# An input load, its transposes and its splits in two halves of the features, with the sum of squares in the middle of the second weight tile

## The chip, the cores and the metric

The kernel is one launch on the 8 cores of one Trainium2 chip. The cores don't talk to each other: each runs the same program on its own window of the prompt and on one of the 8 sample sequences. The metric is the device time in microseconds (us) of the slowest core; a median of several runs is compared.

## The reference, cut to what matters

A decoder step of two layers. Only its first stage is touched by the change: an RMS norm of the input and the first projection of the attention layer.

```
hp = rmsnorm(xp, norm_mix[0])     # x * rsqrt(mean(x*x) + eps) * g
hs = rmsnorm(xs, norm_mix[0])
d  = h @ attn_w_down[0]           # (tokens, 1024) @ (1024, 512 + 256 + 32)
cq  = rmsnorm(d[:, :512], ...)    # then queries, keys, attention, a ConvFFN,
ckv = rmsnorm(d[:, 512:768], ...) # a recurrent layer, a second ConvFFN
```

Each core holds 512 prompt tokens (T = 520 with its 8 sample tokens) of 1024 features in fp32.

## The kernel before

The five engines have programs written out by hand, and semaphores tie them together: nothing reorders the work. Every list below is the order on one engine.

Tokens lie across columns and features across partitions: `xT` is 128 partitions x 8 feature chunks x 520 tokens. The input comes with tokens on partitions, so TensorE turns it (`transpose_inputs`, L425) into PSUM and another engine copies it to `xT` (`x_kept`, L445). Block i of the input (0 to 3: 128 prompt tokens each, 4: the 8 sample tokens) is one DMA (`load_x`, L393, L395) of 4 KB rows. SyncE (SP) issues blocks 0, 2 and 4, ScalarE 1 and 3 and the small parameter rows (L399), which are turned too (L417) and kept in `rpar` (L481): the norm's gain is a column of it.

fp32 products are made of three products of the fp32r kind. Every operand is split into a high part (a rounded copy) and a low part (what is left). For x times its gain, `norm_high` (ScalarE, L324) writes the high part of one chunk (128x520), and `norm_chunk_dve` (VectorE, L336) the low part, after it. For a weight tile (128x1024, eight chunks of 128x128), `split_hi` (ScalarE, L233) and then `split_lo` (GpSimd, L258) do the same; tile 0's low part is written in four quarters (GpSimd, L2731). `tile_product` (TensorE, L264, L265, L267) then runs 48 matmuls of 260 columns for a tile: 8 chunks x two token halves x three products. Tile 0 goes chunk by chunk as the chunks of x come ready (`first_ready` waits on the low parts of weight and x). Other tiles run one token half after the other, 24 matmuls each, and wait for the whole low weight (`w_lo`) ahead of the first.

The norm's factor is a number per token and is applied after the product, when a tile is taken out of PSUM (`down_evacuate`, L654). It is made on the side: ScalarE squares a block along its features and adds up (`input_square`, L457), VectorE makes a diagonal of each sum (L491), TensorE spreads it over the partitions by ones times diagonal (`input_sums`, L434), and ScalarE takes Ln and Exp (`input_root`, L471 to L474). No tile leaves PSUM before that, and tile t+2 reuses the banks of tile t.

The order around the change:

- ScalarE: squares of blocks 0 and 1, copy of block 1, square of block 2, `split_hi` of tile 0; `norm_high` of the eight chunks with `split_hi` of tile 1 after chunk 4; squares of blocks 3 and 4; the root; then `down_act`, whose first steps are `split_hi` of tile 2, the square of tile 0's result, `split_hi` of tile 3.
- VectorE: copies of blocks 0 and 2, `rpar`, blocks 4 and 3 (block 3 in two halves of the chunks); eight `norm_chunk_dve`; five diagonals; the evacuations.
- TensorE: transposes of blocks 0, 1, 2, the parameter rows, 4, 3; tile 0; `input_sums`; tile 1; tiles 2, 3, 4, ...
- GpSimd: low parts of tiles 0, 1, 2, ... as they come.

Of the kernel before, what the change touches and what calls it, by code (L numbers as in the profile page):

```python
# [15 lines left out]
ALU = mybir.AluOpType  # L16
ACT = mybir.ActivationFunctionType
# [112 lines left out]
def build(nc, I, O):  # L130
    with ExitStack() as ctx:
# [141 lines left out]
        def acc(p):  # L273
            return [ps[:, 2 * p, 0:HT], ps[:, 2 * p + 1, 0:HT]]

        def tile_product(pe, t, a, xh, xl, it=0, at=0, kn=8, ready=None, part=None):

            if t:
                pe.wait_ge(w_lo, t + 1 + 4 * it)
            if a >= 2:  # L280
                pe.wait_ge(acc_free[a % 2], a // 2 + 2 * it)
            wh = whi[:, t % RING, :].rearrange("p (k n) -> p k n", n=P)
            wl = wlo[:, t % RING, :].rearrange("p (k n) -> p k n", n=P)
            both = ready or kn < 8 or part
            for h in (slice(0, 2),) if both else (slice(0, 1), slice(1, 2)):
                for k in part or range(kn):
                    if ready:
                        ready(k)
                    mm = product(pe, acc(a % 2)[h], wh[:, at + k, :], wl[:, at + k, :],
                                 halves(xh[:, k, :])[h], halves(xl[:, k, :])[h], k == 0, k == kn - 1)  # L290
            return mm
# [98 lines left out]
        def load_x(sp, i):  # L390

            if i < 4:
                sp.dma_start(xin[:, i, :], I["x_prompt"][i * P:(i + 1) * P, :]).then_inc(s_x[i], 16)  # L393
            else:
                sp.dma_start(xin[0:TN, 4, :], I["x_sample"]).then_inc(s_x[4], 16)  # L395

        def load_rows(act):

# [10 lines left out]
        def transpose_inputs(pe):  # L409

            pe.wait_ge(s_id, 16)
            for i in X_ORDER:
                n = P if i < 4 else TN
                if i == ROWS_AT:
# [5 lines left out]
                pe.wait_ge(s_x[i], 16)  # L420
                if i == 3:
                    pe.wait_ge(xt_ev, 1)
                for c in range(DC):
                    at = XT_BANK[i] * 512 + c * n
                    mm = pe.transpose(ps[:, at // 512, at % 512:at % 512 + n], xin[0:n, i, c * P:(c + 1) * P],  # L425
                                      ident[0:n, 0:n])
                mm.then_inc(xt_ps, 1)
# [10 lines left out]
        def x_kept(eng, copy, i, s_kept):  # L438

            n, b = P if i < 4 else TN, XT_BANK[i]  # L440
            eng.wait_ge(xt_ps, X_ORDER.index(i) + 1)
            src = ps[:, b:b + 2, :].rearrange("p a (c t) -> p (a c) t", t=P) if i < 4 else \
                ps[:, b, 0:DC * TN].rearrange("p (c t) -> p c t", t=TN)
            for c in (slice(0, HALF), slice(HALF, DC)) if i == X_ORDER[-1] else (slice(0, DC),):
                copy(xT[:, c, i * P:i * P + n], src[:, c, :]).then_inc(s_kept, 1)  # L445

        def x_all_kept(eng, last_half=True):

            eng.wait_ge(xt_ev, X_BY_DVE if last_half else X_BY_DVE - 1)
            eng.wait_ge(xt_act, 1)  # L450

        def input_square(act, i):
            n = P if i < 4 else TN
            act.wait_ge(s_x[i], 16)
            if i:
                act.wait_ge(x_sq, i)
            act.activation(sqrow[0:n, :], xin[0:n, i, :], ACT.Square,  # L457
                           accum_out=cols[0:n, 20 + i:21 + i]).then_inc(x_sq, 1)

        def input_squares(act):  # L460

            for i in range(2):
                input_square(act, i)
            x_kept(act, act.copy, X_BY_ACT, xt_act)
            input_square(act, 2)
            split_hi(act, 0)

        def input_root(act):

# [3 lines left out]
            act.wait_ge(n_ln, 1)  # L473
            act.activation(rs[0], rs[0], ACT.Exp, scale=-0.5).then_inc(n_rs, 1)  # L474

        def keep_inputs(dve):

            for i in X_ORDER:
                if i == ROWS_AT:
                    dve.wait_ge(rp_ps, 1)  # L480
                    dve.tensor_copy(rpar[:].rearrange("p a b -> p (a b)"), ps[:, 4, 0:DC * R_ALL]).then_inc(rp_ev, 1)  # L481
                if i != X_BY_ACT:
                    x_kept(dve, dve.tensor_copy, i, xt_ev)
            dve.wait_ge(rp_ev, 1)
            x_all_kept(dve)
            for c in range(DC):
                norm_chunk_dve(dve, 0, c)
            for i in range(len(X_ORDER)):
# [83 lines left out]
        def down_pe(pe):  # L572

            pe.wait_ge(rp_ev, 1)
            x_all_kept(pe)
            for t in range(7):
                if t == KR:
                    rope_tile_product(pe).then_inc(w_used, 1)
                else:
                    tile_product(pe, t, t, xn_hi, xn_lo, ready=first_ready(pe) if t == 0 else None).then_inc(w_used, 1)  # L580
                if t == 0:
                    input_sums(pe)
                if t == 1:
                    pe.wait_ge(n_ln, 1)
                if t == 4:
                    down_sum(pe, 3)
# [2170 lines left out]

        @block.scalar
        def _(act):
            load_x(act, 1)  # L2760
            load_rows(act)
            load_x(act, 3)
            act.preload_act_table_set("natural_log_exp_and_others")
            input_squares(act)
            act.wait_ge(rp_ev, 1)
            for c in range(DC):
# [12 lines left out]
            prompt_act(act)  # L2779
            sample_act(act)  # L2780
            proj_act(act, WO0, 1, WO0 + 3)
            ffn_act(act, 0, FFN0, 1, 2)
            rec_act(act)
            own_norm_act(act)
            states_act(act)
            own_ffn_act(act)

        @block.vector
        def _(dve):
            ch = Chain(dve, d_ch)  # L2790
            keep_inputs(dve)
# [12 lines left out]
            own_lo(dve, 0)  # L2804
            own_out_dve(dve, ch)
            own_ffn_dve(dve, ch)
# [126 lines left out]
```

## Time and profile before

| what | value |
|---|---|
| median of 3 runs | 1010.46 us (1010.23 to 1012.83) |
| the profiled execution | 1009.46 us |
| its span on the slowest core (core 1) | 1007.6 us; the other cores 998.4 to 1005.6 us |
| TensorE matmul busy | 957.2 us, 95% of the span |
| VectorE, ScalarE, GpSimd busy | 62%, 46%, 36% |
| HBM read | 108.58 MB |

The stage of the change is the first 35 us of the span. "Start us" counts from the first instruction of the core. In a chain of waits each step is what released the next one. A matmul's record is longer than its pitch, as matmuls overlap; so the pace of TensorE is read from starts.

### The profile page before, as it was taken

The numbers are of one execution on the slowest core, as the hardware profiler recorded it, in microseconds if no ns is written. First come the engines' busy times: TensorE is split into PE (matmuls) and PEld (weight loads), VectorE is DVE, ScalarE is ACT, GpSimd is POOL, SyncE is SP. The second block draws the span as 40 slices with busy tenths as digits, with TensorE's granted clock in tenths as the row PEclk, the third lists the DMA queues.
The fourth block names the chain that finished last, engine by engine and source line by source line (L and its number), as shares of the span: only waits on it lengthen the run. The fifth ranks groups of instructions, "written<-read, shape, count | busy, mean of one in ns | idle before, by whom it ended". The sixth has DMA issues, their size and how long they took to land.

```text
span 1007.6 us, 17283 instructions; the slowest of 8 cores (998.4 to 1007.6 us)
## 1 busy us (share of the span) xinstructions
PE 957.2 (95%) x6912; PEld 846.6 (84%) x6912; DVE 625.3 (62%) x1140; ACT 460.1 (46%) x826; POOL 362.7 (36%) x297
## 2 busy tenths in 40 slices
PE   4998998989999999999999999999999999989997
PEld 4988885555798999999999999999999998446664
DVE  4257866777455448876126663156762478789996
ACT  5354626666564343222112221122224478769884
POOL 2541535500265084443433434334435733200000
PEclk9998989999999999999999999999999999999999
DMA  7241321100001143444333332323323660979980
GB/s 208 62 87 49 97 60 43 41 8 1 1 1 44 41 113 116 126 147 137 88 101 85 95 95 85 104 85 88 101 85 92 176 193 1 309 244 319 332 299 16
DMA packets 142164, 110.21 MB, mean 109 GB/s; under 512 B 21510, under 2 KB 120526, under 8 KB 142071
## 3 DMA queue, kind: packets, MB, share of 16 engines
q1 hardware_dynamic: 140484, 105.63, 35.4%
q0 software_dynamic: 1280, 2.36, 0.8%
q10 hardware_dynamic: 320, 1.11, 0.4%
q8 instruction: 55, 0.90, 0.4%
q14 instruction: 25, 0.20, 0.1%
HBM read 108.58 MB, written 0.51 MB: 108 GB/s over the span
## 4 chain that ended last, share of the span: by engine, by line
PE 78%; DVE 10%; ACT 6%; issue 3%; DMA 1%; POOL 1%; another core or an unknown queue 1%; DVEq 0%; SPq 0%; ACTq 0%; POOLq 0%
PE ps L264 18%; PE ps L267 17%; PE ps L265 17%; PE ps L2411 3%; PE ps L2413 3%; PE ps L2412 3%; PE ps L1121 2%; PE ps L296 2%; PE ps L1355 2%; PE ps L1357 2%; PE ps L1356 2%; PE ps L1148 2%; PE ps L1137 1%; DVE cols L1225 1%; DMA arena<-in_x_prompt 1%
## 5 line engine op out<-in xcount | busy, mean ns | idle before, releaser
L264 PE MATMUL ps<-split,whi 128*128 128x260 f32 x1600 | 451.0, 286 | 12.8 <-DVE wlo L258 3.8
L265 PE MATMUL ps<-split,whi 128*128 128x260 f32 x1600 | 446.9, 283 | 0.0
L267 PE MATMUL ps<-split,wlo 128*128 128x260 f32 x1600 | 428.1, 283 | 0.0
L258 POOL TENSOR_TENSOR wlo<-raw,whi 128x1024 fp32r<-128x1024 f32 x92 | 225.0, 2447 | 261.0 <-ACT whi L233 261.0
L264 PEld LDWEIGHTS ps<-split,whi 128*128 128x128 f32 x1600 | 302.8, 189 | 16.0 <-issue 8.3
L265 PEld LDWEIGHTS ps<-split,whi 128*128 128x128 f32 x1600 | 303.0, 189 | 0.2
L267 PEld LDWEIGHTS ps<-split,wlo 128*128 128x128 f32 x1600 | 292.3, 189 | 0.0
L233 ACT CAST whi<-raw 128x1024 fp32r<-128x1024 f32 x98 | 102.1, 1042 | 165.8 <-DMA raw<-in_ffn_w_up 106.9
L371 DVE TENSOR_TENSOR xT<-xT,ps 128x520 f32<-128x520 f32 x24 | 16.7, 696 | 99.7 <-PE ps L267 99.7
L1850 ACT ACTIVATE arena<-arena 128x522 f32<-128x522 f32 x24 | 15.4, 642 | 117.0 <-DVE arena L1908 117.0
L2404 DVE TENSOR_TENSOR split<-arena,hi_ring 128x1024 fp32r<-128x1024 f32 x56 | 64.8, 1219 | 0.1
L2397 ACT CAST hi_ring<-arena 128x1024 fp32r<-128x1024 f32 x56 | 54.9, 1042 | 0.0
L1225 DVE TENSOR_REDUCE cols<-ps 128x1 f32<-128x128 f32 (+1 forms) x64 | 31.1, 485 | 31.6 <-PE ps L1123 25.9
L1121 PE MATMUL ps<-arena 97*128 97x128 f32 (+3 forms) x128 | 48.7, 465 | 0.0
L1920 DVE TENSOR_TENSOR arena<-arena,work 128x520 f32<-128x520 f32 x24 | 41.7, 1735 | 0.8
L324 ACT ACTIVATE split<-xT,rpar 128x520 fp32r<-128x520 f32 x24 | 16.9, 726 | 52.8 <-DVE xT L371 30.7
L2411 PE MATMUL ps<-hi_ring,own_split 128*74 128x512 f32 x96 | 38.3, 399 | 0.5 <-DVE own_split L2480 0.4
L346 POOL TENSOR_TENSOR work<-work 128x520 f32<-128x520 f32 x14 | 20.9, 1495 | 47.5 <-ACT work L331 47.4
L2413 PE MATMUL ps<-hi_ring,own_split 128*74 128x512 f32 x96 | 37.7, 393 | 0.0
L1783 DVE TENSOR_TENSOR arena<-ps,work 128x260 f32<-128x260 f32 x32 | 13.7, 429 | 37.3 <-PE ps L267 37.1
L1607 DVE TENSOR_REDUCE ssq<-arena 128x16 f32<-128x1024 f32 x16 | 19.5, 1220 | 26.6 <-ACT arena L1467 26.6
L1914 DVE TENSOR_TENSOR arena<-arena,ps 128x260 f32<-128x260 f32 x24 | 10.2, 426 | 39.9 <-PE ps L267 37.1
(372 smaller groups left out, 1645.7 us busy)
## 6 DMA issues: line engine op xcount, KB each, us to landing
raw<-in_ffn_w_up SPq DMA_DIRECT2D x48, 512.0 KB, 4.0
arena<-in_ffn_w_up SPq DMA_DIRECT2D x10, 2048.0 KB, 22.4
raw<-in_ffn_w_down SPq DMA_DIRECT2D x24, 512.0 KB, 3.6
arena<-in_ffn_w_down SPq DMA_DIRECT2D x4, 2048.0 KB, 23.5
raw<-in_attn_w_o SPq DMA_DIRECT2D x8, 512.0 KB, 4.0
raw<-in_rec_w_in SPq DMA_DIRECT2D x8, 512.0 KB, 5.6
raw<-in_attn_w_down SPq DMA_DIRECT2D x6, 512.0 KB, 8.9
raw<-in_attn_w_uq SPq DMA_DIRECT2D x48, 64.0 KB, 2.6
```

What stands on the lines that cost most here:

```text
L233: act.copy(whi[:, t % RING, :], raw[:, t % RING, :]).then_inc(w_hi, 1)
L258: pool.tensor_tensor(wlo[:, t % RING, :], raw[:, t % RING, :], f32(whi[:, t % RING, :]), ALU.subtract).then_inc(w_lo, 1)
L264: pe.matmul(o, wh, a, start=first, stop=False)
L265: pe.matmul(o, wh, b, start=False, stop=False)
L267: mm = pe.matmul(o, wl, a, start=False, stop=last)
L1121: pe.matmul(ps[:, S_BANK[u % 3], 0:n], qc[0:97, h, qb * P:(qb + 1) * P], kcat[0:97, h % 4, 0:n], start=True, stop=False)
L1225: dve.tensor_reduce(cols[:, u % 4:u % 4 + 1], ps[:, S_BANK[u % 3], 0:n], AX.X, ALU.max, negate=True)\
L1920: ch(dve.tensor_tensor(hf[:, j, :], hf[:, j, :], rs[0], ALU.mult))
L2397: act.copy(hi, src).then_inc(w_hi, 1)
L2404: dve.tensor_tensor(lo, src, f32(hi), ALU.subtract).then_inc(own_low, 1)
L2411: pe.matmul(out, xh, wh, start=first, stop=False)
L2413: return pe.matmul(out, xl, wh, start=False, stop=last)
```

## The change

The input is loaded, turned and split by halves of its features. A DMA now brings two token blocks (g = 0: blocks 0 and 1, g = 1: blocks 2 and 3) of one half of the features (h = 0 or 1), in runs of 2 KB: as many bytes as a block had. SyncE issues (0,0), the sample and (1,0); ScalarE (0,1), the rows and (1,1). TensorE turns half 0 of the four blocks, the rows, the sample, then half 1. ScalarE copies blocks 1 and 3 of half 0, VectorE blocks 0 and 2; in half 1 ScalarE takes 0 and 2, VectorE 1 and 3.

`norm_high` and `norm_chunk_dve` of chunks 0 to 3 stand right behind the copies of half 0; then come the copies of half 1, then chunks 4 to 7. All four squares of the prompt now follow the splits on ScalarE; the sample's square goes to VectorE as a product and a reduction. `input_sums` moves from between tiles 0 and 1 to the middle of tile 1, between its two token halves. `split_hi` of tile 1 stays behind chunk 4, the root stays behind the squares, and `down_act` behind the root. The diff, cut to its core:

```diff
-        def tile_product(pe, t, a, xh, xl, it=0, at=0, kn=8, ready=None, part=None):
+        def tile_product(pe, t, a, xh, xl, it=0, at=0, kn=8, ready=None, part=None, between=None):
...
             for h in (slice(0, 2),) if both else (slice(0, 1), slice(1, 2)):
+                if between and h.start:
+                    between(pe)
...
-        XT_BANK = [0, 2, 6, 0, 5]
-        X_ORDER, ROWS_AT = [0, 1, 2, 4, 3], 4
-        X_BY_ACT, X_BY_DVE = 1, 5
+        X_HALF = D // 2
+        XT_BANK = [[0, 1, 2, 3], [5, 6, 7, 3]]
+        X_BY_ACT, X_BY_DVE = [[1, 3], [0, 2]], 5
+        sample_sq = area(A_CKV, D)
+        def load_x(sp, h, g):
+            c = slice(h * X_HALF, (h + 1) * X_HALF)
+            sp.dma_start(xin[:, 2 * g:2 * g + 2, c],
+                         I["x_prompt"][2 * g * P:2 * (g + 1) * P, c].rearrange("(i p) n -> p i n", p=P))\
+              .then_inc(s_x[2 * h + g], 16)
...
+            for h in range(2):
+                for i in range(4):
+                    if i % 2 == 0:
+                        pe.wait_ge(s_x[2 * h + i // 2], 16)
+                    if h == 1 and i == 3:
+                        pe.wait_ge(xt_act, 2)
+                    for c in range(HALF):
+                        at = h * X_HALF + c * P
+                        mm = pe.transpose(ps[:, XT_BANK[h][i], c * P:(c + 1) * P], xin[:, i, at:at + P], ident)
+                    mm.then_inc(xt_ps, 1)
+                if h == 0:
...
+        def x_half_kept(eng, h):
+            eng.wait_ge(xt_ev, (3, 5)[h])
+            eng.wait_ge(xt_act, (2, 4)[h])
...
-        def keep_inputs(dve):
+        def keep_inputs(dve, ch):
+            for i in (0, 2):
+                x_kept(dve, dve.tensor_copy, 0, i, xt_ev)
+            dve.wait_ge(rp_ps, 1)
+            dve.wait_ge(xt_ps, 5)
...
+            x_half_kept(dve, 0)
+            for c in range(HALF):
                 norm_chunk_dve(dve, 0, c)
-            for i in range(len(X_ORDER)):
+            for i in (1, 3):
+                x_kept(dve, dve.tensor_copy, 1, i, xt_ev)
+            x_half_kept(dve, 1)
+            for c in range(HALF, DC):
+                norm_chunk_dve(dve, 0, c)
+            ch(dve.tensor_tensor(sample_sq[0:TN, :], xin[0:TN, 4, :], xin[0:TN, 4, :], ALU.mult))
+            ch(dve.tensor_reduce(cols[0:TN, 24:25], sample_sq[0:TN, :], AX.X, ALU.add))
+            for i in range(5):
                 n = P if i < 4 else TN
-                dve.wait_ge(x_sq, i + 1)
+                if i < 4:
+                    dve.wait_ge(x_sq, i + 1)
                 dve.tensor_scalar(diag[0:n, i, 0:n], ident[0:n, 0:n], cols[0:n, 20 + i:21 + i], None,
...
-            x_all_kept(pe)
+            x_half_kept(pe, 0)
             for t in range(7):
                 if t == KR:
                     rope_tile_product(pe).then_inc(w_used, 1)
+                elif t == 1:
+                    tile_product(pe, t, t, xn_hi, xn_lo, between=input_sums).then_inc(w_used, 1)
                 else:
...
-                if t == 0:
-                    input_sums(pe)
...
-            for i in (0, 2, 4):
-                load_x(sp, i)
+            load_x(sp, 0, 0)
+            load_sample(sp)
+            load_x(sp, 1, 0)
...
-            load_x(act, 1)
+            load_x(act, 0, 1)
             load_rows(act)
-            load_x(act, 3)
+            load_x(act, 1, 1)
             act.preload_act_table_set("natural_log_exp_and_others")
-            input_squares(act)
+            for i in X_BY_ACT[0]:
+                x_kept(act, act.copy, 0, i, xt_act)
+            split_hi(act, 0)
             act.wait_ge(rp_ev, 1)
-            for c in range(DC):
-                if c % HALF == 0:
-                    x_all_kept(act, c > 0)
+            x_half_kept(act, 0)
+            for c in range(HALF):
                 norm_high(act, 0, c)
-                if c == 4:
+            for i in X_BY_ACT[1]:
+                x_kept(act, act.copy, 1, i, xt_act)
+            x_half_kept(act, 1)
+            for c in range(HALF, DC):
+                norm_high(act, 0, c)
+                if c == HALF:
                     split_hi(act, 1)
-            for i in range(3, len(X_ORDER)):
+            for i in range(4):
                 input_square(act, i)
             input_root(act)
             down_act(act)
```

## Rows read from the trace of the kernel before

**Rows 1.** The page: busy time by engine; time stands behind the name.
```profile
PE 957.2 (95%) x6912; PEld 846.6 (84%) x6912; DVE 625.3 (62%) x1140; ACT 460.1 (46%) x826; POOL 362.7 (36%) x297
```

**Rows 2.** Chain of waits in order of time, core 1: start us, us, what.
```profile
1.21 8.23 DMA arena<-in_x_prompt
9.58 5.02 PE ps L425 x24
...
18.37 6.79 DVE split L336 x6
...
27.69 1.21 PE ps L434 x10
...
52.16 0.71 DVE arena L654
```

**Rows 3.** ScalarE in order of time: start us, us, work, count, idle before.
```profile
15.22 1.03 ACT L233 CAST whi<-raw 128x1024 fp32r<-128x1024 f32 x1
17.52 3.21 ACT L324 ACTIVATE split<-xT,rpar 128x520 fp32r<-128x520 f32 x5 [1.26 <-issue]
23.44 1.04 ACT L457 ACTIVATE work<-arena 128x1024 f32<-128x1024 f32 x1
24.66 1.06 ACT L457 ACTIVATE work<-arena 8x1024 f32<-8x1024 f32 x1
28.93 0.60 ACT L471 ACTIVATE work<-ps 128x512 f32<-128x512 f32 x1 [3.12 <-PE ps L434]
30.17 1.04 ACT L233 CAST whi<-raw 128x1024 fp32r<-128x1024 f32 x1
```

**Rows 4.** VectorE in order of time, the same columns.
```profile
16.74 1.29 DVE L445 COPY xT<-ps 128x512 f32<-128x512 f32 x2 [0.55 <-PE ps L425]
22.32 2.83 DVE L336 SCALAR_TENSOR_TENSOR split<-xT,rpar,split 128x520 fp32r<-128x520 f32 x1
25.74 0.75 DVE L336 SCALAR_TENSOR_TENSOR split<-xT,rpar,split 128x520 fp32r<-128x520 f32 x1
26.41 1.00 DVE L491 TENSOR_SCALAR work<-cst,cols 128x128 f32<-128x128 f32 x5
34.88 0.70 DVE L654 TENSOR_TENSOR arena<-ps,work 128x520 f32<-128x520 f32 x1 [3.89 <-PE ps L267]
```

**Rows 5.** GpSimd in order of time, the same columns.
```profile
16.33 2.77 POOL L2731 TENSOR_TENSOR wlo<-raw,whi 128x256 fp32r<-128x256 f32 x4 [15.89 <-ACT whi L233]
21.74 2.86 POOL L258 TENSOR_TENSOR wlo<-raw,whi 128x1024 fp32r<-128x1024 f32 x1 [2.64 <-ACT whi L233]
31.28 2.40 POOL L258 TENSOR_TENSOR wlo<-raw,whi 128x1024 fp32r<-128x1024 f32 x1 [6.69 <-ACT whi L233]
```

**Rows 6.** TensorE: weight loads of transposes, first matmuls of tiles 0 and 1.
```profile
9.55 3.27 PEld L425 LDWEIGHTS ps<-cst,arena 128*128 128x128 f32 x16 [9.55 <-issue]
13.15 1.21 PEld L425 LDWEIGHTS ps<-cst,arena 128*128 128x128 f32 x8 [0.33 <-DMA arena<-in_x_prompt]
...
19.80 0.36 PE L264 MATMUL ps<-split,whi 128*128 128x260 f32 x1 [3.10 <-DVE split L336]
...
28.82 0.39 PE L264 MATMUL ps<-split,whi 128*128 128x260 f32 x1
```

**Rows 7.** Stretches: busy us and count by engine, granted clock, DMA share, GB/s; the last on core 3.
```profile
9.00:12.00 3.00, 2.42 (x12) 2.45 (x13) 0.45 (x1) 2.30 (x4) 0.00 (x0) 1.00 0.99 327
13.00:16.00 3.00, 3.00 (x30) 2.67 (x29) 1.37 (x3) 2.74 (x4) 0.00 (x0) 1.00 1.08 306
21.00:24.00 3.00, 3.00 (x16) 3.00 (x16) 3.00 (x3) 3.00 (x5) 2.26 (x1) 0.50 0.12 26
30.00:33.00 3.00, 3.00 (x27) 3.00 (x26) 0.70 (x1) 2.68 (x4) 1.72 (x1) 1.00 0.35 102
...
18.50:25.00 6.50, 5.23 (x24) 5.26 (x25) 5.65 (x7) 6.50 (x11) 2.92 (x2) 0.50 0.51 138
```

**Rows 8.** The page's costliest groups: a reduction on VectorE (mean ns behind busy us).
```profile
L1607 DVE TENSOR_REDUCE ssq<-arena 128x16 f32<-128x1024 f32 x16 | 19.5, 1220 | 26.6 <-ACT arena L1467 26.6
```

More of the change, by code:

```diff
@@ L385, in build, with load_sample @@
         diag = work[:, 3 * T:3 * T + 5 * P].rearrange("p (a b) -> p a b", a=5)
-        XT_BANK = [0, 2, 6, 0, 5]
-        X_ORDER, ROWS_AT = [0, 1, 2, 4, 3], 4
-        X_BY_ACT, X_BY_DVE = 1, 5
[L390 to L395, printed above, removed]
+        X_HALF = D // 2
[7 more added lines that the diff above has]
+              .then_inc(s_x[2 * h + g], 16)
+        def load_sample(sp):
+            sp.dma_start(xin[0:TN, 4, :], I["x_sample"]).then_inc(s_x[4], 16)
         def load_rows(act):
@@ L411, in transpose_inputs @@
             pe.wait_ge(s_id, 16)
-            for i in X_ORDER:
-                n = P if i < 4 else TN
-                if i == ROWS_AT:
+            for h in range(2):
[9 more added lines that the diff above has]
+                if h == 0:
                     pe.wait_ge(s_nat, 16)
@@ L419, in transpose_inputs @@
                     mm.then_inc(rp_ps, 1)
-                pe.wait_ge(s_x[i], 16)
-                if i == 3:
-                    pe.wait_ge(xt_ev, 1)
-                for c in range(DC):
[L424 to L427, printed above, removed]
+                    pe.wait_ge(s_x[4], 16)
+                    for c in range(DC):
+                        at = DC * R_ALL + c * TN
+                        mm = pe.transpose(ps[:, 4, at:at + TN], xin[0:TN, 4, c * P:(c + 1) * P], ident[0:TN, 0:TN])
+                    mm.then_inc(xt_ps, 1)
         def input_sums(pe):
-            for i in range(len(X_ORDER)):
+            for i in range(5):
                 n = P if i < 4 else TN
@@ L436, in input_sums, with x_kept @@
             mm.then_inc(n_ss, 1)
[L438 to L450, printed above, removed]
+        def x_kept(eng, copy, h, i, s_kept):
+            eng.wait_ge(xt_ps, 5 * h + i + 1)
+            copy(xT[:, h * HALF:(h + 1) * HALF, i * P:(i + 1) * P],
+                 ps[:, XT_BANK[h][i], :].rearrange("p (c t) -> p c t", t=P)).then_inc(s_kept, 1)
+        def x_half_kept(eng, h):
+            eng.wait_ge(xt_ev, (3, 5)[h])
+            eng.wait_ge(xt_act, (2, 4)[h])
         def input_square(act, i):
-            n = P if i < 4 else TN
-            act.wait_ge(s_x[i], 16)
+            act.wait_ge(s_x[i // 2], 16)
+            act.wait_ge(s_x[2 + i // 2], 16)
             if i:
                 act.wait_ge(x_sq, i)
[L457 to L466, printed above, removed]
+            act.activation(sqrow, xin[:, i, :], ACT.Square, accum_out=cols[:, 20 + i:21 + i]).then_inc(x_sq, 1)
         def input_root(act):
@@ L474, in input_root @@
             act.activation(rs[0], rs[0], ACT.Exp, scale=-0.5).then_inc(n_rs, 1)
-        def keep_inputs(dve):
[L478 to L483, printed above, removed]
+        def keep_inputs(dve, ch):
[3 more added lines that the diff above has]
+            dve.wait_ge(xt_ps, 5)
+            dve.tensor_copy(rpar[:].rearrange("p a b -> p (a b)"), ps[:, 4, 0:DC * R_ALL]).then_inc(rp_ev, 1)
+            dve.tensor_copy(xT[:, :, TP:T], ps[:, 4, DC * R_ALL:DC * (R_ALL + TN)].rearrange("p (c t) -> p c t", t=TN))\
+               .then_inc(xt_ev, 1)
             dve.wait_ge(rp_ev, 1)
-            x_all_kept(dve)
-            for c in range(DC):
+            x_half_kept(dve, 0)
+            for c in range(HALF):
                 norm_chunk_dve(dve, 0, c)
-            for i in range(len(X_ORDER)):
+            for i in (1, 3):
[5 more added lines that the diff above has]
+            ch(dve.tensor_reduce(cols[0:TN, 24:25], sample_sq[0:TN, :], AX.X, ALU.add))
+            for i in range(5):
                 n = P if i < 4 else TN
-                dve.wait_ge(x_sq, i + 1)
+                if i < 4:
+                    dve.wait_ge(x_sq, i + 1)
                 dve.tensor_scalar(diag[0:n, i, 0:n], ident[0:n, 0:n], cols[0:n, 20 + i:21 + i], None,
@@ L2759, in _ @@
         def _(act):
-            load_x(act, 1)
+            load_x(act, 0, 1)
             load_rows(act)
-            load_x(act, 3)
+            load_x(act, 1, 1)
             act.preload_act_table_set("natural_log_exp_and_others")
-            input_squares(act)
+            for i in X_BY_ACT[0]:
+                x_kept(act, act.copy, 0, i, xt_act)
+            split_hi(act, 0)
             act.wait_ge(rp_ev, 1)
-            for c in range(DC):
-                if c % HALF == 0:
-                    x_all_kept(act, c > 0)
+            x_half_kept(act, 0)
+            for c in range(HALF):
                 norm_high(act, 0, c)
-                if c == 4:
+            for i in X_BY_ACT[1]:
[4 more added lines that the diff above has]
+                if c == HALF:
                     split_hi(act, 1)
-            for i in range(3, len(X_ORDER)):
+            for i in range(4):
                 input_square(act, i)
@@ L2790, in _ @@
             ch = Chain(dve, d_ch)
-            keep_inputs(dve)
+            keep_inputs(dve, ch)
             down_dve(dve)
```

## The prediction

> **What bounds the kernel now.** I read the busy shares first: TensorE has 95% of the span [rows 1], so what counts is where TensorE waits, or stands still, and on what. Then the chain of waits in order of time [rows 2]: in the first 28 us it is the input's DMA (to 9.44 us), the transposes, VectorE's low parts of x (L336, 6.79 us of the chain) and only then TensorE again, with the ten small matmuls of the sums in it. From tile 1 on it is matmuls to 52 us. So the stage of the change is bound by VectorE until tile 0 ends at about 27.4 us, and by TensorE after that. Third, the order on each engine [rows 3 to 6], as it shows what ended last at each step; fourth, the stretches with the granted clock [rows 7].
>
> Three things in these rows carry the argument.
>
> First, GpSimd's weight split and VectorE's x split keep each other out. A low part of x takes 0.75 us, at a pitch of 0.67: two of them fill 25.15 to 26.49 [rows 4]. The one that starts at 22.32 takes 2.83 us, because tile 1's low weight runs on GpSimd from 21.74 to 24.60 [rows 4, 5]; it ends 0.55 us behind it. Copies out of PSUM take 0.645 us each beside GpSimd's quarters [rows 4, 5], so they aren't held.
>
> Second, TensorE's clock fell behind its wait for VectorE. From 21 to 24 us the granted clock is 0.50 (1.2 of 2.4 GHz) and 16 matmuls are counted, from 30 to 33 us it is 1.00 and 27 are counted; on core 3 the low stretch lasts 6.5 us [rows 7]. In this kernel it cost core 1 nothing, as VectorE was later still.
>
> Third, tile 2 had 0.9 us to spare. The sums end at 28.90 [rows 2], the root runs from 28.93, then comes the high part of tile 2 (30.17, 1.04 us) [rows 3] and its low part (31.28 to 33.68) [rows 5]. Tile 1 starts at 28.82 [rows 6] and ends at about 34.6 (its evacuation starts at 34.88 [rows 4]). From the end of the sums to a usable tile 2 it is therefore 33.68 - 28.90 = 4.8 us; a whole tile covered it.
>
> **The change part by part.** All times are of core 1.
>
> *Loads.* A DMA has 512 KB as before, with the same bytes ahead of it on either queue, and the DMA engines are full (share 0.99 and 1.08) [rows 7]. So (0,0) lands at 9.44, where block 0 did, and half 1 at about 13.1, where TensorE waited for block 2 [rows 2, 6]. The sample's issue now stands ahead of (1,0) on SP: 1 us or so, hidden behind a backlog that lasts until 13 us. Runs of 2 KB for 4 KB: weights come in runs of 512 bytes, and in the stretch in which they flow the rate is 306 GB/s against 327 with x [rows 7]; I take zero, and at the worst those 6% on the 7 us for 2 MB, 0.4 us. The Trainium skill, in "DMA: Bandwidth & Descriptors", section "Why small descriptors are slow (HBM only)", gives each packet a fixed cost of some three cycles beside one per 32 bytes: 67 cycles for 2 KB against 131 for 4 KB, by my estimate 2% on the input, 0.15 us, which the sum would then have more.
>
> *Transposes.* The same 48. Sixteen take 3.27 us from 9.55 [rows 6], so half 0 is in PSUM at about 13.1; the rows and the sample take some 1.3 us, and 16 more at 0.15 us (1.21 / 8 [rows 6]) end at 16.6. `rpar` and the sample are copied by 14.8. No cost on the path, no gain either: the end is that of before.
>
> *Squares off ScalarE's front.* ScalarE has the high part of weight 0 before it as soon as block 3's copy is done (13.75) and the weight has landed. Before, that cast started at 15.22 right behind other work [rows 3], so the landing is between 13.1 and 15.2; I take 14.4, in the middle, and the cast ends at 15.3. The first high part of x follows at 15.3 instead of 17.52 [rows 3]. That is the gain: 1 us for GpSimd (15.4 for 16.33), 2 us for VectorE.
>
> *What eats it.* From 15.4 on GpSimd's four quarters (2.77 us) and four low parts of x (4 x 0.67) take turns: from 16.33 to the fourth low part, at 21.7, it was 5.3 us before; now it is 20.6. Then two copies of half 1 stand in VectorE's order, 1.3 us [rows 4]: 21.9. ScalarE waits for them and needs 0.75 us for the high part of chunk 4, then does the high part of tile 1, 1.0 us: 23.6. GpSimd's low part of tile 1 runs to 26.1 (2.40 uncontended [rows 5]) and is again ahead of chunk 5 on VectorE, as chunk 5's high part comes 0.65 us behind that cast. Chunks 5, 6 and 7 end at 26.65, 27.3 and 28.0; before, the last ended at 26.49. Tile 0 ends 1.5 us later.
>
> *Sums in the middle of tile 1.* Nothing is removed from TensorE: the ten matmuls move, 1.4 us with them [rows 2, 6]. Half a tile (2.9 us) now hides what makes them. ScalarE's last high part ends at 25.5 and four squares of 1.22 us (23.44 to 24.66 [rows 3]) at 30.4; VectorE ends at 28.0, then the sample's product and reduction, 1.2 us each by the nearest row [rows 8] (the sample's square cost ScalarE as much as a block's [rows 3], so 8 partitions are no cheaper), and five diagonals, 1.0 us [rows 4]: 31.6. TensorE arrives at 28.9 + 2.9 = 31.8. Covered by 0.2 us; without that cover each microsecond lands on the path.
>
> *The root and tile 2.* `down_act` is unchanged: the cast of tile 2 is queued behind the root on ScalarE, GpSimd's low part behind the cast, tile 2 behind that. It still takes 4.8 us from the end of the sums, while only half a tile, 2.9 us, is left to run. TensorE waits 1.9 us, where it had 0.9 to spare. Tile 3 is no issue: its low part follows at once and has all of tile 2.
>
> Sum at full clock: 1.5 + 1.9 = 3.4 us later at the start of tile 2.
>
> *The clock.* TensorE has 48 matmuls for tile 0 between 17.5 and 28.9 us, at 0.12 each 5.8 us of work, with a hole of 2 us for the copies and one of 2.4 us behind the tile 1 split. The wait ahead of tile 0 before was 3.1 us [rows 6], and a stretch at 0.50 followed that lasted at least 3 us here and 6.5 on core 3 [rows 7]. I expect 0.50 when chunk 5 starts, at 26.85. From there on TensorE sets the pace. By the counts, 16 against 27 in 3 us, a microsecond at 0.50 loses 0.4; by the two levels 0.5; I take 0.45. Of a low stretch as long as those, 2 to 5.5 us can lie behind 26.85: 0.9 to 2.5 us, and I take 4 us of it, 1.8. The bounds of this term are 0 and 2.5.
>
> In all 3.4 + 1.8 = 5.2 us. From tile 2 the chain runs on through TensorE to 52 us and then in steps that follow one another [rows 2]; no load waits for the clock on the wall, so the delay stays. The profiled execution took 1009.46 us (span 1007.6): 1014.7. It stands 1.0 below the median, 1010.46: 1015.7.
>
> **The rivals.**
>
> *The clock stays up.* For it: TensorE works on four chunks, on and off, from 17.5. Against: one wait of 3.1 us was enough before. 3.4 us: 1013.9.
>
> *It falls twice.* The new wait for tile 2, 1.9 us, brings a second low stretch; 3 us or a little more of it, as at 21 us, is worth 1.7 at the most. For it: the same holes that I count on. Against: the work around it is dense. 6.9 us: 1017.4.
>
> *Not slower: the early start wins.* If VectorE gets ahead of GpSimd, so that the four low parts run straight behind their high parts (to 18.8), the copies end at 20.1, chunk 4's high part at 20.8, tile 1's at 21.8, and the last chunk, never held, at 23.9; tile 0 ends at 24.8, 2.6 us early, and the 1.9 us wait leaves a gain of 0.7: 1009.8. It decides from 1.9 us on: tile 0 has to end by 25.5. Against it: the 2.83 us record, and the order on ScalarE, which puts the tile 1 split ahead of chunk 5. A real gain would need the wait for tile 2 gone as well, and nothing in the diff shortens root, cast and low part.
>
> *The sums wait.* If VectorE's two sample instructions or the squares are 1 to 2 us slower than their rows, the sums slip by as much: up to 2 us on top of 3.4. With the low clock this hides, as the first half of tile 1 gets longer. It is inside the range.
>
> **How the numbers follow.** Clock falls once (1015.7): 0.50. Clock stays up (1013.9): 0.24. Falls twice (1017.4): 0.18. Early start wins (1009.8): 0.05. Something else that shows no loss: 0.03. The two steps on which 3.4 us rest have bounds: w0's landing, -0.6 to +0.8; loads, to +0.4; the turns of GpSimd and VectorE, -0.8 (copies beside quarters) to +0.3. So 1.9 to 4.9 with a full clock, and up to 8.1 with it low twice, the rest in the middle and the first stretch at its bound of 2.5 (3.4 + 2.5 + 1.7 = 7.6) and half a microsecond of the loads and the cast's landing. Range 1012.2 to 1018.6. A measurement of this kernel can tell 0.3%, 3.0 us, from no change. Of the case without a fall about a third lies under it, 0.08, and a little of the forecast, 0.03; with the early start and half of the last case that makes 0.17. Faster by more: 0.02. Slower by more: 0.81.
>
> **What the profile after would show.** First high part of x near 15.3; four low parts done near 20.6; a low part of about 2.9 us for chunk 5 beside tile 1's split; tile 0's end near 28.9 (30.7 with the low clock); a stretch at 0.50 behind 24 us; the sums without a wait in tile 1; and a wait of TensorE of about 1.9 us for GpSimd at tile 2, which is the step I am surest of. Wrong would be: tile 0 ending before 27.4, or tile 2 starting without that wait.

## The result and the profile after

The changed kernel took 1017.22 us (median) against 1010.46: 6.8 us more. The ratio of the runs is 1.0074, with a 95% interval of 1.0043 to 1.0106, so between 4 and 11 us of loss; the forecast was 5.2 us, 1015.7. The ratio leaves out one execution of the changed kernel (1099.80 us), in which a whole die ran at a lower clock. The profiled execution took 1015.81 us, with a span of 1014.0 us on core 2.

The slowest core is another one than before, so the comparison needs a measure that takes in all eight. This table has the mean over the cores of the start (or end) of one record each, in us from the span's start, read from the timeline of each core. "t1 to t4" is the time from the evacuation of tile 1 to that of tile 4; behind tile 4 the chain of waits goes on in steps that follow one another.

| kernel | first transpose | first high part of x | last low part ends | root starts | tile 1 out | tile 4 out | t1 to t4 |
|---|---|---|---|---|---|---|---|
| before | 8.84 | 17.15 | 25.87 | 28.61 | 34.58 | 51.85 | 17.28 |
| after | 10.01 | 15.81 | 28.17 | 35.33 | 38.40 | 59.05 | 20.65 |

So TensorE is 7.2 us later when tile 4 leaves PSUM. The end of the kernel moves by about as much (6.8 us between the medians, 8.5 in the mean span of the cores in the two profiled executions), so the loss was made in the first 60 us. It has three parts: the last low part of x ends 2.3 us later; from there to the end of tile 1 it is 10.23 us instead of 8.71, 1.5 more; from tile 1 to tile 4 it is 3.4 more.

The chain of waits of the changed kernel, core 2, in order of time (start us, us, what):

```profile
3.07 12.37 DMA raw<-in_attn_w_down
15.47 0.87 ACT whi L233
...
21.53 1.21 DVE xT L452 x2
22.80 0.60 issue
23.40 1.03 ACT whi L233
24.43 0.64 ACT split L326
25.09 2.35 DVE split L338
27.58 0.56 PE ps L264
...
34.62 1.21 PE ps L445 x10
35.82 0.32 PE ps L264
38.88 1.79 issue
40.68 0.36 PE ps L264
```

Where [rows 2] began with the input's DMA, the chain now begins with the DMA of tile 0's weights. Where it had six low parts of x in one piece, it now goes through the copies of half 1 on VectorE, a weight cast and a high part of x on ScalarE, and a single low part of 2.35 us, the one of chunk 5. Behind tile 1 stands a wait of 1.79 us. The lines that answer to [rows 3 to 5], first ScalarE, then VectorE, then GpSimd, on core 2 (start us, us, work, count, idle before):

```profile
15.47 1.05 ACT L233 CAST whi<-raw 128x1024 fp32r<-128x1024 f32 x1 [0.17 <-DMA raw<-in_attn_w_down]
16.42 2.58 ACT L326 ACTIVATE split<-xT,rpar 128x520 fp32r<-128x520 f32 x4
...
22.77 0.73 ACT L326 ACTIVATE split<-xT,rpar 128x520 fp32r<-128x520 f32 x1 [2.82 <-DVE xT L452]
23.40 1.03 ACT L233 CAST whi<-raw 128x1024 fp32r<-128x1024 f32 x1
...
35.86 0.60 ACT L472 ACTIVATE work<-ps 128x512 f32<-128x512 f32 x1 [4.73 <-PE ps L445]
...
37.10 1.03 ACT L233 CAST whi<-raw 128x1024 fp32r<-128x1024 f32 x1
```

```profile
17.28 4.26 DVE L338 SCALAR_TENSOR_TENSOR split<-xT,rpar,split 128x520 fp32r<-128x520 f32 x4 [0.98 <-ACT split L326]
21.46 1.28 DVE L452 COPY xT<-ps 128x512 f32<-128x512 f32 x2
23.63 0.76 DVE L338 SCALAR_TENSOR_TENSOR split<-xT,rpar,split 128x520 fp32r<-128x520 f32 x1 [0.89 <-ACT split L326]
25.09 3.68 DVE L338 SCALAR_TENSOR_TENSOR split<-xT,rpar,split 128x520 fp32r<-128x520 f32 x3 [0.71 <-ACT split L326]
...
31.18 1.00 DVE L501 TENSOR_SCALAR work<-cst,cols 128x128 f32<-128x128 f32 x5
```

```profile
16.60 3.71 POOL L2742 TENSOR_TENSOR wlo<-raw,whi 128x256 fp32r<-128x256 f32 x4 [16.15 <-ACT whi L233]
24.51 2.36 POOL L258 TENSOR_TENSOR wlo<-raw,whi 128x1024 fp32r<-128x1024 f32 x1 [4.20 <-ACT whi L233]
38.21 4.71 POOL L258 TENSOR_TENSOR wlo<-raw,whi 128x1024 fp32r<-128x1024 f32 x2 [11.34 <-ACT whi L233]
```

The four quarters stretch from 2.77 to 3.71 us, as VectorE now takes turns with them; the four low parts take 4.26. ScalarE idles for 2.82 us until half 1 is copied, and only then casts tile 1, so that GpSimd starts its low part at 24.51, just ahead of chunk 5. Tile 2's low part starts at 38.21, while tile 1's last matmul starts at 38.60, and TensorE stands still for it. The stretches of core 2 with the granted clock (the third number from the right), which answer to [rows 7]:

```profile
24.00:28.00 4.00, 1.91 (x8) 1.67 (x9) 3.29 (x3) 3.89 (x7) 2.36 (x1) 0.59 0.00 0
28.00:32.00 4.00, 4.00 (x22) 4.00 (x22) 3.93 (x9) 2.90 (x6) 0.00 (x0) 0.56 0.01 4
36.00:40.00 4.00, 2.88 (x24) 2.67 (x23) 1.78 (x3) 3.92 (x7) 1.79 (x1) 1.00 0.00 1
40.00:44.00 4.00, 3.32 (x19) 3.35 (x20) 4.00 (x4) 1.23 (x2) 4.00 (x3) 0.72 0.48 130
```

There are two stretches of low clock: one while tile 0 ends and tile 1 begins, and one behind the wait for tile 2. Seven of the eight cores have the second one and take 20.82 to 20.87 us from tile 1 to tile 4. Core 1 doesn't have it and takes 19.32. Before, it was 17.28 on each. That splits the 3.4 us: the wait is 19.32 - 17.28 = 2.04 us, the second stretch 1.53 us on seven of eight, 1.3 in the mean.

### The profile page after: what moved, and what is told of

Read it like the earlier page. It is cut to its first block, busy times and chain, and to the rows that moved or that the text cites. A ratio compares the mean times of both kernels' runs of the same rounds, so it can differ in the third digit from the quotient of the medians.

```text
span 1014.0 us, 17288 instructions; the slowest of 8 cores (1008.1 to 1014.0 us)
## 1 busy us (share of the span) xinstructions
PE 961.0 (95%) x6912; PEld 850.8 (84%) x6912; DVE 639.6 (63%) x1142; ACT 460.2 (45%) x827; POOL 364.2 (36%) x297
## 4 chain that ended last, share of the span: by engine, by line
PE 80%; DVE 10%; ACT 4%; issue 3%; DMA 2%; POOL 1%; SPq 0%; DVEq 0%; ACTq 0%; POOLq 0%
PE ps L264 18%; PE ps L267 17%; PE ps L265 17%; PE ps L2421 3%; PE ps L2422 3%; PE ps L2423 3%; PE ps L1131 2%; PE ps L298 2%; PE ps L1158 2%; PE ps L1365 2%; PE ps L1367 2%; PE ps L1366 2%; PE ps L1147 1%; PE ps L2063 1%; DMA raw<-in_attn_w_down 1%
## 5 line engine op out<-in xcount | busy, mean ns | idle before, releaser
L1930 DVE TENSOR_TENSOR arena<-arena,work 128x520 f32<-128x520 f32 x24 | 39.4, 1644 | 0.8
L338 DVE SCALAR_TENSOR_TENSOR split<-xT,rpar,split 128x520 fp32r<-128x520 f32 x24 | 24.1, 1021 | 16.5 <-ACT split L326 16.5
```

What stands on the lines that cost most here:

```text
L1930: ch(dve.tensor_tensor(hf[:, j, :], hf[:, j, :], rs[0], ALU.mult))
```

## The experiments

My theory was that the loss sits in three places of TensorE's path: GpSimd's low part of tile 1 ahead of chunk 5, the low clock behind that hole, and the wait for tile 2's low part with a second low clock behind it. The rivals put it elsewhere: in the loads, in VectorE's order of copies, in the late squares. The kernel before was run beside each group of experiments, and their ratios are to it: it took 1008.34 us in the median beside the first four, 1009.74 beside the sums in the middle and the reordered loads. By time alone the first three can't be told from the changed kernel, as their intervals overlap with its own; their parts are read from one profiled execution each. The means over the cores, with the columns of the table above:

| kernel | first transpose | first high part of x | last low part ends | root starts | tile 1 out | tile 4 out | t1 to t4 |
|---|---|---|---|---|---|---|---|
| tile 2's cast ahead of the root | 9.68 | 15.72 | 27.69 | 35.33 | 38.40 | 55.68 | 17.28 |
| sums between the tiles (6 cores) | 10.25 | 16.20 | 28.20 | 32.90 | 38.99 | 56.27 | 17.28 |
| tile 1's cast early | 10.00 | 15.97 | 25.79 | 31.90 | 34.97 | 55.43 | 20.45 |
| both casts early | 10.22 | 16.05 | 25.80 | 31.15 | 34.22 | 51.50 | 17.28 |
| before, sums in the middle | 8.61 | 16.56 | 25.59 | 31.04 | 34.10 | 54.56 | 20.46 |
| before, runs of 2 KB | 8.92 | 18.22 | 26.90 | 29.65 | 35.62 | 52.89 | 17.28 |
| after, one block a DMA | 9.86 | 15.66 | 27.89 | 34.78 | 37.85 | 58.69 | 20.84 |
| both casts early, loads reordered | 7.53 | 13.78 | 24.51 | 29.86 | 32.92 | 50.20 | 17.28 |

### Tile 2's cast ahead of the root

```diff
             for i in range(4):
                 input_square(act, i)
+            split_hi(act, 2)
             input_root(act)
...
-                if t + LEAD != KR:
+                if t and t + LEAD != KR:
                     split_hi(act, t + LEAD)
```

> The changed kernel, but ScalarE makes the high part of tile 2 ahead of the root, not behind it. Theory (the wait for tile 2's low weight and the second clock stretch behind it are about half of the loss): GpSimd starts tile 2's low part near 32 us instead of 38.2 on core 2, TensorE no longer waits at tile 2 (1.8 us), the low-clock stretch between 40 and 48 us is gone on the seven cores that have it (worth about 1.5 us), and tile 4's evacuation starts about 3.3 us earlier than the changed kernel's 58.0 to 59.8 us; time about 1014. Rival (the loss lies ahead of tile 1, in loads, copies and low parts, and the clock falls for other reasons): tile 4's evacuation moves by 1.8 us at the most, a stretch of low clock after 36 us stays, time 1015.5 or more.

Measured: 1013.60 us, ratio to before 1.0057 (1.0028 to 1.0086). ScalarE and GpSimd on core 2:

```profile
30.02 1.03 ACT L233 CAST whi<-raw 128x1024 fp32r<-128x1024 f32 x1
```

```profile
31.13 2.37 POOL L258 TENSOR_TENSOR wlo<-raw,whi 128x1024 fp32r<-128x1024 f32 x1 [5.27 <-ACT whi L233]
```

and the stretches of core 2 behind tile 1:

```profile
36.00:40.00 4.00, 4.00 (x35) 4.00 (x35) 1.79 (x4) 3.08 (x6) 0.40 (x1) 1.00 0.00 1
40.00:44.00 4.00, 4.00 (x36) 4.00 (x35) 4.00 (x4) 1.23 (x2) 4.00 (x3) 1.00 0.52 130
```

TensorE is busy through both stretches at a clock of 1.00. All eight cores take 17.28 us from tile 1 to tile 4, as before, and tile 4 leaves 3.4 us earlier than in the changed kernel. So the late cast is the cause of the wait, and without the wait no core has the second stretch. The root itself starts at the same 35.33: it was the place of the cast that cost, not the root.

### The sums between tiles 0 and 1 again

```diff
-                elif t == 1:
-                    tile_product(pe, t, t, xn_hi, xn_lo, between=input_sums).then_inc(w_used, 1)
...
+                if t == 0:
+                    input_sums(pe)
```

> The changed kernel, but the sums stand between tiles 0 and 1 again, as before. Theory: TensorE waits up to 0.8 us for the diagonals behind tile 0 (they end at 32.2 on core 2, tile 0 near 31.5), but a whole tile then covers root, cast and low part, so the wait at tile 2 and the second low-clock stretch go: tile 4's evacuation about 2.7 us earlier than in the changed kernel, time about 1014.5. Rival (the middle of tile 1 is the better place, as the squares are late): the sums wait for 2 us or more behind tile 0 and tile 4's evacuation doesn't move, time 1017.

Measured: 1013.36 us, ratio 1.0036 (1.0009 to 1.0064). The table leaves out the cores 0 and 1, whose granted clock was 0.81 from 40 us on in this execution. On the other six tile 4 leaves 3.0 us earlier than on the same six of the changed kernel (59.23), and t1 to t4 is 17.28. TensorE's ten matmuls of the sums, on core 2 and then on core 7:

```profile
30.10 1.68 PE L445 MATMUL ps<-work,cst 128*128 128x128 f32 x10
```

```profile
30.29 2.60 PE L445 MATMUL ps<-work,cst 128*128 128x128 f32 x10 [0.87 <-DVE work L501]
```

In the trace of before they took 1.37 us. On core 2 they wait for nothing; they take longer because the granted clock is still 0.50 from 30 to 30.5 us and 0.82 in the half microsecond behind. On core 7 they wait 0.87 us for the first diagonal, on core 3 0.24, on the other four of the six not at all. So the old place costs little even with squares this late, far less than the middle of tile 1 costs as long as the cast of tile 2 stays behind the root; how much it would cost with TensorE at full clock ahead of it isn't shown.

### Tile 1's cast early

```diff
             for i in X_BY_ACT[1]:
                 x_kept(act, act.copy, 1, i, xt_act)
+            split_hi(act, 1)
             x_half_kept(act, 1)
             for c in range(HALF, DC):
                 norm_high(act, 0, c)
-                if c == HALF:
-                    split_hi(act, 1)
```

> The changed kernel, but ScalarE makes the high part of tile 1 while it waits for half 1's copies, ahead of chunk 4. Theory (tile 1's low part on GpSimd holds chunk 5 on VectorE): GpSimd's low part runs at about 21.5 to 23.9, beside copies out of PSUM, no low part of x takes more than 1 us behind chunk 4, the last ends near 26.4 instead of 28.8 on core 2, and the sums end 2.4 to 3.4 us earlier; the wait at tile 2 (1.8 us) and the second low-clock stretch stay; time about 1014. Rival (VectorE's order of copies and low parts sets tile 0's end, not GpSimd): the last low part ends within 0.7 us of the changed kernel's 28.8, time 1016.5.

Measured: 1013.76 us, ratio 1.0045 (1.0018 to 1.0071). VectorE and then GpSimd on core 2:

```profile
19.98 1.27 DVE L452 COPY xT<-ps 128x512 f32<-128x512 f32 x2
22.15 2.77 DVE L338 SCALAR_TENSOR_TENSOR split<-xT,rpar,split 128x520 fp32r<-128x520 f32 x4 [0.89 <-ACT split L326]
```

```profile
19.92 2.36 POOL L258 TENSOR_TENSOR wlo<-raw,whi 128x1024 fp32r<-128x1024 f32 x1 [1.09 <-ACT whi L233]
```

GpSimd works from 19.92 to 22.28, beside VectorE's copies out of PSUM, which keep their 0.64 us each. The four low parts of half 1 then take 2.77 us together; before the edit the last three alone took 3.68. Over the cores the last low part ends 2.4 us earlier and the root starts 3.4 us earlier. The further microsecond is the clock: on four cores the root follows the last low part by 5.3 to 5.4 us, on four by 6.9, where the changed kernel has 6.8 to 7.7. So the low stretch can't be laid to the hole at chunk 5 alone. On core 2 of the changed kernel it had begun ahead of that hole, which lasts from 25.6 to 27.6 us, and behind the wait for half 1's copies:

```profile
24.00:24.50 0.50, 0.00 (x0) 0.00 (x0) 0.39 (x1) 0.50 (x2) 0.00 (x0) 1.00 0.00 0
25.00:25.50 0.50, 0.50 (x4) 0.50 (x4) 0.41 (x1) 0.50 (x2) 0.50 (x1) 0.50 0.00 0
```

The wait at tile 2 stays, with 19.3 us to tile 4 on two cores and 20.8 on six.

### Both casts early

> The changed kernel with both casts early: tile 1's ahead of chunk 4 and tile 2's ahead of the root. Theory: the two gains add, as they lie at different places of TensorE's path: tile 4's evacuation 5.5 to 6.5 us earlier than in the changed kernel (52 to 54 us), so within 1 us of the kernel before; time 1010.5 to 1011.5. Rival (they share a cause, such as the clock, and the second one brings little): tile 4's evacuation 3 to 4 us earlier, time 1013.5 or more.

The edit is the two above together. Measured: 1009.91 us, ratio 1.0005 (0.9981 to 1.0030). Tile 4 leaves at 51.50, 7.5 us earlier than in the changed kernel, where the two edits alone gave 3.4 and 3.6; they add, and a little more. I had put 5.5 to 6.5. The rest is the clock ahead of tile 1, in core 2's stretches:

```profile
20.00:24.00 4.00, 2.11 (x18) 1.93 (x17) 3.11 (x6) 2.67 (x5) 2.37 (x1) 1.00 0.08 17
24.00:28.00 4.00, 4.00 (x36) 4.00 (x36) 3.93 (x7) 3.66 (x7) 0.00 (x0) 1.00 0.13 29
28.00:32.00 4.00, 4.00 (x34) 3.86 (x33) 0.80 (x4) 2.99 (x6) 2.24 (x1) 1.00 0.36 106
```

Here and on five other cores it stays at 1.00 from 16 to 52 us; on two it is low for a while before 24 us. Up to the cast of tile 2, near 29 us, this kernel is the one of the section above, where four cores had a low stretch there. So this part differs from one execution to the next, and isn't shown to come from the edit. Nor does the wait for half 1's copies tell the two cases apart. The first matmul behind it, on core 2 of the changed kernel, where the clock falls, and then of this one, where it stays at 1.00:

```profile
24.54 0.41 PE L264 MATMUL ps<-split,whi 128*128 128x260 f32 x1 [1.84 <-DVE split L338]
```

```profile
23.14 0.36 PE L264 MATMUL ps<-split,whi 128*128 128x260 f32 x1 [1.89 <-DVE split L338]
```

With the full clock the first half of tile 1 no longer stretches, and still the root starts 5.33 to 5.36 us behind the last low part on every core. In the kernel before it was 2.44 us on core 1 (from 26.49 to 28.93); with half a tile more, 2.88 us (a sixth of the 17.28 for three tiles), that makes 5.32: the late squares cost nothing.

### The kernel before with the sums in the middle

Only this part of the change, in the kernel before: the `between` argument of `tile_product` and

```diff
+                elif t == 1:
+                    tile_product(pe, t, t, xn_hi, xn_lo, between=input_sums).then_inc(w_used, 1)
...
-                if t == 0:
-                    input_sums(pe)
```

> The kernel before with one part of the change alone: the sums in the middle of tile 1. Theory (the middle leaves half a tile to cover 4.8 us of root, cast and low part): tile 0's end as before, tile 1 starts 1.4 us earlier, its end as before, then a wait of about 1.9 us ahead of tile 2 and, on most cores, a second stretch of low clock behind it worth 1.5 us: tile 4's evacuation at a mean of 53.9 (no second stretch) to 55.4 us over the cores, where before it is 51.9; 2 to 3.5 us slower, ratio 1.002 to 1.0035. Rival (the wait came from the late squares of the change, and with early squares the middle is harmless): tile 4's evacuation within 0.5 us of 51.9.

Measured: 1013.47 us, ratio 1.0024 (1.0005 to 1.0042). Here all squares are early, and still t1 to t4 is 19.3 us on two cores and 20.8 on six. Tile 4 leaves 2.7 us later than before. The rival fell: the wait doesn't come from the late squares. Core 4, without a second low stretch, then core 2, with one:

```profile
36.00:40.00 4.00, 3.41 (x28) 3.44 (x29) 4.00 (x4) 1.14 (x2) 4.00 (x3) 1.00 0.59 130
```

```profile
36.00:40.00 4.00, 3.58 (x19) 3.61 (x20) 4.00 (x5) 0.97 (x2) 4.00 (x4) 0.64 0.45 124
```

In the same 4 us one counts 28 matmuls, the other 19.

### Short runs in the kernel before

```diff
-                sp.dma_start(xin[:, i, :], I["x_prompt"][i * P:(i + 1) * P, :]).then_inc(s_x[i], 16)
+                for c in (slice(0, D // 2), slice(D // 2, D)):
+                    sp.dma_start(xin[:, i, c], I["x_prompt"][i * P:(i + 1) * P, c]).then_inc(s_x[i], 16)
```

with waits for 32 in place of 16.

> The kernel before, but each block of the input comes in two DMAs of half the features, in runs of 2 KB instead of 4 KB; the bytes ahead of each block, its queue and its place are the same. Theory (short runs make the first loads slower): transposes start near 10.0 us (mean over the cores) instead of 8.84, as with the change, and fewer GB/s flow between 3 and 9 us. Rival (the run length costs nothing; it is chance, or which rows are read together): they start within 0.4 us of 8.84.

This asks why the first transpose starts 1.2 us later with the change. Measured: it starts at 8.92, where it was 8.84. My theory fell: runs of 2 KB don't delay the first block. The last block did come later, by a mean of 1.1 us at the first high part, but most of it on two cores (20.7 and 21.0 us). One execution isn't enough to lay that to the runs. Its two executions, 1022.12 us in the median, lie too far apart (1011.65 and 1032.60) to tell anything of the time.

### The changed kernel with one block a DMA

```diff
-            sp.dma_start(xin[:, 2 * g:2 * g + 2, c],
-                         I["x_prompt"][2 * g * P:2 * (g + 1) * P, c].rearrange("(i p) n -> p i n", p=P))\
-              .then_inc(s_x[2 * h + g], 16)
+            for i in (2 * g, 2 * g + 1):
+                sp.dma_start(xin[:, i, c], I["x_prompt"][i * P:(i + 1) * P, c]).then_inc(s_x[2 * h + g], 16)
```

with waits for 32 on these semaphores.

> The changed kernel, but each DMA of half the features of two blocks is cut into two DMAs of one block each (128 rows of 2 KB), in the same order on the same queues. Theory A (what makes half 0 land 1.2 us later than block 0 did is the DMA that gathers two blocks): transposes start near 8.9 us (mean over the cores) instead of 10.0. Theory B (it is reading half of every row first, whatever the DMA's shape): they start within 0.4 us of 10.0. In either case the clock, the hold by tile 1's low part and the wait at tile 2 stay as in the changed kernel, and so does the time, 1015 to 1019.

Measured: the first transpose at 9.86, one execution of 1013.16 us. So the shape of the DMA isn't it either, and theory B holds: the six kernels that read the halves of all rows with the change's queues start at 9.7 to 10.2, the three that read whole blocks at 8.6 to 8.9, in one profiled execution each. Why remains open. Between 3 and 6 us the eight cores took 228 GB/s in the mean with the change and 273 before, at nearly the same busy share of the DMA engines; three cores took more than before, and core 2 fell furthest, from 309 to 122. Core 2 before, then after:

```profile
3.00:6.00 3.00, 0.00 (x0) 0.00 (x0) 0.00 (x0) 0.39 (x1) 0.00 (x0) 1.00 1.01 309
```

```profile
3.00:6.00 3.00, 0.00 (x0) 0.00 (x0) 0.00 (x0) 0.48 (x1) 0.00 (x0) 1.00 0.92 122
```

### Both casts early, with the loads in another order

To both early casts this adds another order of the loads: ScalarE's queue, whose first DMA has no constants ahead of it, takes blocks 0 and 1, and tile 0's weights go ahead of (1,0).

```diff
-            load_x(sp, 0, 0)
+            load_x(sp, 0, 1)
             load_sample(sp)
-            load_x(sp, 1, 0)
             load_tile(sp, 0, down_src(0))
+            load_x(sp, 1, 0)
...
-            load_x(act, 0, 1)
+            load_x(act, 0, 0)
```

> The changed kernel with both casts early, and besides: ScalarE's queue loads (0,0) and SP's (0,1), and weight tile 0 is loaded ahead of (1,0). Theory (ScalarE's first DMA lands some 2 us before SP's second, so TensorE can start on blocks 0 and 1 earlier, and the cast of tile 0 waits for no DMA any more): transposes start near 8.7 us instead of 10.2 (mean over the cores), the first high part of x near 14.4 instead of 16.0, the last low part near 24.4, tile 4's evacuation near 50.0, where it is 51.9 before and 51.5 with both casts early; 1.5 to 2 us faster than before, ratio 0.998. Rival (what holds VectorE is the exclusive use with GpSimd and half 1's copies, and half 1 now lands later): tile 4's evacuation stays at 51 to 52, ratio 1.000.

Measured: 1008.10 us against 1009.74 for the kernel before beside it, ratio 0.9981 (0.9965 to 0.9998). The first transpose starts at 7.53, the first high part at 13.78, 2.3 us earlier than with the casts alone; of this 1.3 us are left at tile 4, at 50.20. On core 2 the transposes of half 1 now wait 1.91 us for their DMA, as its load stands behind the weights:

```profile
7.54 1.57 PEld L426 LDWEIGHTS ps<-cst,arena 128*128 128x128 f32 x8 [7.54 <-issue]
10.09 1.57 PEld L426 LDWEIGHTS ps<-cst,arena 128*128 128x128 f32 x8 [0.98 <-DMA arena<-in_x_prompt]
...
15.68 3.27 PEld L426 LDWEIGHTS ps<-cst,arena 128*128 128x128 f32 x16 [1.91 <-DMA arena<-in_x_prompt]
```

So the halves, both early casts and these loads together are worth 0.2% against the kernel before, and the halves with the casts alone nothing that can be told from none (1.0005 above). What these loads would bring to the kernel before, without the halves, was not run.

## Why the prediction was right, and where it was not

The direction and the mechanism held, and the time lies in the range. The likeliest case was not the one that came.

*The early start.* Forecast 15.3 us for the first high part; 15.81 in the mean, 15.95 on core 1, for which it was worked out. So the gain was 1.6 us on core 1 and 1.3 in the mean, where the forecast had 2.2. The term that was too small is the landing of tile 0's weights, taken at 14.4 us. On core 1 ScalarE's copies ended at 13.80, as forecast (13.75), and the cast then waited for the weights:

```profile
14.99 1.05 ACT L233 CAST whi<-raw 128x1024 fp32r<-128x1024 f32 x1 [1.19 <-DMA raw<-in_attn_w_down]
```

It waited for them on every core, 0.17 to 1.19 us. The second sixteen transposes took 3.27 us on core 1, not 2.4, but the copies behind them came later still.

*The turns of GpSimd and VectorE, the copies, tile 1's low part.* The order was as forecast, and so was chunk 5's low part: 2.35 us in the chain on core 2, "about 2.9" in the forecast. The last one ended at 28.3 on core 1 (forecast 28.0), 2.3 us later than before in the mean (forecast 1.5). From the first high part to the last low part it was 12.36 us in the mean, 3.6 more than before, and the forecast had 3.7: the 0.8 us that it was short lie in the early start. Moving tile 1's cast took the 2.3 us away (25.79 against 25.87 before). The Trainium skill, in "SBUF — State Buffer", section "SBUF: two separate sides", says that a VectorE instruction with two SBUF inputs and a GpSimd instruction that reads SBUF share a pair of ports, that whichever starts first has it for its whole instruction, and that the other is fully blocked. The trace of before agrees: a low part of x takes 0.75 us alone and 2.83 beside tile 1's low part on GpSimd [rows 4, 5], and copies out of PSUM, at 0.645 us beside GpSimd's quarters, aren't held.

*Loads at no cost, 0.4 us at most.* This step missed. The first transpose starts 1.2 us later in the mean. I read it on core 1 alone, where it is 9.50 for 9.55; on core 0 it is 9.47 for 7.91, on core 2 11.09 for 7.89. In these two executions the four cores that were late before (1, 3, 4 and 6) start within 0.2 us of where they did, and the four early ones lose 1.6 to 3.2 us; core 1 is one of the late. On every core ScalarE had its copies done before tile 0's weights landed, so the later transposes alone did not set the first high part; whether the weights came later for the same cause no run shows. The estimate of 0.15 us from the Trainium skill's "DMA: Bandwidth & Descriptors", section "Why small descriptors are slow (HBM only)", was a price for the runs, and for the first block the runs do cost next to nothing (8.92 against 8.84); it is the order by halves that costs, by a cause that no run here names.

*The sums covered by half a tile.* Held: the diagonals end at 32.18 on core 2, the sums start at 34.45, later than forecast for the low clock. At full clock, in the kernel with both casts early, the last diagonal ended up to 0.3 us behind the start of the sums and still held none up, so the cover of 0.2 us was used up. (The terms that I gave for VectorE add up to 31.4 and not 31.6, the low end at full clock to 2.0 and not 1.9.)

*The wait at tile 2.* Forecast 1.9 us, measured 2.04, and its cause, the cast behind the root, was shown from both sides: moved away it goes, and the sums' place alone brings it into the kernel before.

*The clock.* The first low stretch was forecast with 1.8 us. From the last low part to the end of tile 1 it is 10.23 us in the mean, 8.42 in the kernel with both casts early, where the clock stays up: 1.8 (1.5 more than before, where some cores had a little of it). It began earlier than forecast on core 2, between 24.5 and 25 us and not at 26.85, behind the wait for half 1's copies. The step that failed is that of the second: I gave "it falls twice" 0.18, because the work around the wait is dense. It fell on seven of eight cores and cost 1.53 us on each. That rival's 1017.4 us is near the 1017.2 measured, in part by luck: against its terms of 1.5, 1.9, 1.8 and 1.7 us stand 2.3, 2.0, 1.5 and 1.3, so the first, which was short, made up for the two of the clock, which were long, and an interval of 4 to 11 us can't tell it from the forecast. The trace of before had shown a wait of 3.1 us followed by a low stretch [rows 6, 7]; here one of 2 us was followed by one, on seven cores of eight. It need not be: five cores of the kernel with both casts early wait 1.72 to 1.89 us for half 1's copies and stay at 1.00 (the wait at tile 2 is 1.79 us in the chain above, counted the same way). Sum against before, by means: 2.3 + 1.5 + 2.0 + 1.3 = 7.1 us, for 1.5 + 1.8 + 1.9 = 5.2 in the forecast.

*The rival on the other side*, an early start that wins, failed at the point that was named for it: tile 0 had to end by 25.5 us, and the last low part ended at 28.2.

## What to carry to other kernels

When a step moves towards its consumer, look at all that is queued behind it on its engine: the sums moved by half a tile, but with them went the root, and behind the root a weight cast and a subtraction for a tile that has nothing to do with the sums. Price a wait of TensorE as more than its length, since a low clock can follow it: here 2.04 us of wait cost 3.57 on seven of eight cores. It is a risk and not a fixed price, as waits of nearly that length passed without one. And size a stage on several cores: the one that ended last before the change was not one on which the loads got slower.

## What the runs showed of the hardware that was not expected

- Before the change one core of each pair (0 and 1, 2 and 3, 4 and 5, 6 and 7) starts its transposes at 7.9 to 8.1 us and the other at 9.5 to 10.0, in the profiled execution. With the change it is 9.4 to 11.1 us, in no such order.
- Very small VectorE work is held for the whole of a GpSimd instruction as well. A 128x128 cast took 0.21 us in the trace of before and 2.43 us in that of after, beside GpSimd's low parts of tiles 3 and 4, and a 128x16 operation 2.43 where it had taken 0.22; no matmul waited for them. Core 2 of the changed kernel:

```profile
40.58 2.43 DVE L508 CAST mask<-cst 128x128 bf16<-128x128 f32 x1
44.12 2.43 DVE L513 TENSOR_SCALAR rows_at<-pt,cst 128x16 int32<-128x16 int32 x1
```
